# Two prompt layers of a diffusion backbone: down projection by token group, each group's norms placed between the other group's matmuls

### What does this kernel compute?

```python
def trunk_layer(x, cond, layer, common, mix, ctx_kv):
    m = silu(cond) @ mod_w + mod_b
    sh1, sc1, g1, sh2, sc2, g2 = split(m, 6)
    h = rms_norm(x, norm_g[0]) * (1 + sc1) + sh1
    mixed, kv = mixer(h)                       # layer 0: conv + diff. attention; layer 1: windowed GQA
    x = x + g1 * rms_norm(mixed, norm_g[1])    # "postnorm"
    h = rms_norm(x, norm_g[2]) * (1 + sc2) + sh2   # "prenorm"
    gate, up = split(h @ w_gu, 2)              # 1024 x 5632
    f = (silu(gate) * up) @ w_down             # 2816 x 1024
    x = x + g2 * rms_norm(f, norm_g[3])
    return x, kv
```

### What was edited?

- Down projection by group: all 8 chunks of group 0, then all 8 of group 1. Each `w_down` piece of the prompt layers is loaded twice, 16 loads a layer in place of 8, each used for 22 matmuls.
- In the prompt layers a norm's squares, sums and elementwise passes become generators (`chain`), and `weave` puts a given number of their steps after each chunk of the other group's matmuls. Squares of the projections' outputs are placed with the chunks themselves. The first three gate/up pieces run for group 0 alone, then for group 1.
- The prompt's `warm` fillers after the out-projections and after the down projections, and those ahead of layer 1, are gone (360 of the 660); those of the first norm and of the sample stay.
- The first four modulation pieces of layer 1 stand between the gate/up pieces of layer 0.
- In layer 0 the heads and the convolution of group 1 are normed between the out-projection's chunks of group 0.

```diff
-    def plan_rest(self, l):
+    def plan_rest(self, l, groups, mods=False):
...
+            if mods and i in MODS_AT:                      # (4, 6, 8, 10)
+                m = MODS_AT.index(i)
+                self.pieces.append((("mod", 1, m), [(8, 512, 0, 512, "modw1", m * 512, 512)]))
...
-        for c in range(8):
-            self.pieces.append((("dn", l, c), [(JC, 128, 0, 128, "w_down%d" % l, c * 128, 128)]))
+        for g in groups:
+            for c in range(8):
+                self.pieces.append((("dn", l, g, c), [(JC, 128, 0, 128, "w_down%d" % l, c * 128, 128)]))
...
+    def chain(self, l, nG, g, rn, mver, xver, nxt):
+        bk = None
+        for c in range(8):
+            self.xadd(l, nG, g, c, rn, mver, xver)
+            if nxt is not None:
+                q = self.square_x(xver, g, c)
+                yield
+                if c == 0:
+                    bk = self.bank(6 + g)
+                self.sum_in(bk, q, c)
+            yield
+        if nxt is not None:
+            l2, nA, nB, hver, hfree = nxt
+            rn2 = self.rstd(bk)
+            yield
+            for c in range(8):
+                self.hmake(l2, nA, nB, g, c, rn2, xver, hver, hfree)
+                if c % 2 == 1:
+                    yield
+    def weave(self, main, *sides):
+        for _ in main:
+            for side, n in sides:
+                for _ in range(n):
+                    next(side, None)
...
+    def down_group(self, l, g, ver, xchain):
+        bk = self.bank(6 + g)
+        q = None
+        for c in range(8):
+            w = self.piece(("dn", l, g, c))
+            self.add("toM", w=w, nk=JC, cc=0, src="big", g=g, W=512, c=c, bk=self.bank(), mver=ver + "f", h=(ver, g) if c == 0 else None,
+                     wfirst=True, wlast=True)
+            if q is not None:
+                self.sum_in(bk, q, c - 1)
+            q = self.square_m(ver + "f", g, c)
+            yield
+        self.sum_in(bk, q, 7)
+        xchain.append(self.rstd(bk))
+    def prompt_rest(self, l, ver, ready, nxt):
+        self.set_rr(range(6))
+        b0, b1 = self.piece(("out", l, 0)), self.piece(("out", l, 1))
+        r = []
+        self.weave(self.out_group(l, 0, b0, b1, ver + "o", ver + "b", r), (ready, 2))
+        self.rest(ready)
+        self.add("pemark", name=ver + "_out0")
+        ch0 = self.chain(l, 2, 0, r[0], ver + "o", ver + "m", (l, 4, 3, ver + "h", ver + "_out0"))
+        self.weave(self.out_group(l, 1, b0, b1, ver + "o", ver + "b", r), (ch0, 2))
+        self.add("pemark", name=ver + "_out1")
+        self.rest(ch0)
+        ch1 = self.chain(l, 2, 1, r[1], ver + "o", ver + "m", (l, 4, 3, ver + "h", ver + "_out1"))
+        ws = [self.piece(("gu", l, i)) for i in range(3)]
+        self.weave(self.gu_alone(ws, 0, ver, ver + "_out1"), (ch1, 4))
+        self.rest(ch1)
+        for g in self.gu_alone(ws, 1, ver, None):
+            pass
+        for g in self.gu_both(l, ver, l == 0):
+            pass
+        self.add("pemark", name=ver + "_gu")
+        f = []
+        for _ in self.down_group(l, 0, ver, f):
+            pass
+        ch0 = self.chain(l, 5, 0, f[0], ver + "f", ver + "x", nxt)
+        self.weave(self.down_group(l, 1, ver, f), (ch0, 3))
+        self.add("pemark", name=ver + "_ffn")
+        self.rest(ch0)
+        return self.chain(l, 5, 1, f[1], ver + "f", ver + "x", nxt)
...
+        for _ in self.heads_ready(0):
+            pass
+        return self.prompt_rest(0, "p0", self.heads_ready(1), (1, 1, 0, "p1a", "p0_gu"))
...
+        self.weave(self.proj1(ws, 0), (ch1, 2))
+        self.rest(ch1)
+        for _ in self.proj1(ws, 1):
+            pass
...
             elif k == "rstd":
+                e.wait_ge(act_done.handle, act_done.n)
                 full(s.bk)
```

More of the change, by code:

```diff
@@ L24 @@
 N_TA, N_TD, N_SQ, N_P, N_STG, N_XB, N_RS = 3, 3, 4, 6, 2, 2, 2
+MODS_AT = (4, 6, 8, 10)
 DGRP = ((0, 8), (8, 16), (16, 24), (24, 31))
@@ L157, in sumsq, with square, square_m, square_x @@
         for i, (t, c, col, ev) in enumerate(srcs):
-            self.add("sq", t=t, c=c, col=col, W=W, ev=ev, bk=bk, first=i == 0, last=i == len(srcs) - 1, sq=self.n("sq"))
-        return bk
+            q = self.square(t, c, col, W, ev)
+            self.add("sqm", W=W, bk=bk, first=i == 0, last=i == len(srcs) - 1, sq=q)
+        return bk
+    def square(self, t, c, col, W, ev):
+        q = self.n("sq")
+        self.add("sqa", t=t, c=c, col=col, W=W, ev=ev, sq=q)
+        return q
+    def square_m(self, mver, g, c):
+        return self.square("M", c, g * 512, 512, ("M", mver, g, c))
+    def square_x(self, xver, g, c):
+        return self.square("x", c, g * 512, 512, ("x", xver, g, c))
+    def sum_in(self, bk, q, c):
+        self.add("sqm", W=512, bk=bk, first=c == 0, last=c == 7, sq=q)
+    def rstd(self, bk):
+        rn = self.n("rn")
+        self.add("rstd", bk=bk, W=512, scale=1.0 / 1024.0, rn=rn)
+        return rn
+    def xadd(self, l, nG, g, c, rn, mver, xver):
+        self.add("xadd", l=l, nG=nG, ci=0, g=g, c=c, W=512, x0=0, rn=rn, mver=mver, xver=xver, td=self.n("td"), mod=c == 0, last=c == 7)
+    def hmake(self, l, nA, nB, g, c, rn, xver, hver, hfree):
+        self.add("hmake", l=l, nA=nA, nB=nB, ci=0, t="x", c=c, s0=g * 512, d0=g * 512, W=512, rn=rn, td=self.n("td"), ev=("x", xver, g, c),
+                 hver=hver, g=g, hfree=hfree if c == 0 else None, mod=c == 0, last=c == 7)
+    def chain(self, l, nG, g, rn, mver, xver, nxt):
[22 more added lines that the diff above has]
+                    next(side, None)
+    def rest(self, side):
+        for _ in side:
+            pass
     def warm(self, n):
@@ L218, in ffn @@
         for c in range(8):
-            w = self.piece(("dn", l, c))
+            w = self.piece(("dn", l, 0, c))
             for gi, (g, W) in enumerate(groups):
@@ L225, in ffn, with out_group @@
             self.postnorm(l, ci, 5, g, W, xoff, ver + "f", ver + "x")
+    def out_group(self, l, g, b0, b1, mver, hver, xchain):
+        bk = self.bank(6 + g)
+        q = None
+        for c in range(8):
+            w = b0 if c < 4 else b1
+            self.add("toM", w=w, nk=8, cc=c % 4, src="hT", g=g, W=512, c=c, bk=self.bank(), mver=mver, h=(hver, g) if c == 0 else None,
+                     wfirst=g == 0 and c % 4 == 0, wlast=g == 1 and c % 4 == 3)
+            if q is not None:
+                self.sum_in(bk, q, c - 1)
+            q = self.square_m(mver, g, c)
+            yield
+        self.sum_in(bk, q, 7)
+        xchain.append(self.rstd(bk))
@@ new lines, in gu_step, with gu_alone @@
+    def gu_step(self, w, i, jj, g, ver, first, wfirst, wlast, big_free):
+        self.add("gu", w=w, j=i * 2 + jj, jj=jj, g=g, W=512, bg=self.bank(), bu=self.bank(), ta=self.n("ta"), ver=ver,
+                 h=(ver + "h", g) if first else None, wfirst=wfirst, wlast=wlast, big_free=big_free if first and g == 0 else None)
+    def gu_alone(self, ws, g, ver, big_free):
+        for i, w in enumerate(ws):
+            for jj in range(2):
+                self.gu_step(w, i, jj, g, ver, i == 0 and jj == 0, jj == 0 and g == 0, jj == 1 and g == 1, big_free)
+                yield
@@ new lines, in gu_both @@
+    def gu_both(self, l, ver, mods):
+        mbk = None
+        for i in range(3, 11):
+            if mods and i in MODS_AT:
+                m = MODS_AT.index(i)
+                if m == 0:
+                    mbk = self.bank(6)
+                self.mod_piece(1, m, mbk, m == 0)
+                if m == 3:
+                    self.mod_end(1, 0, mbk)
+            w = self.piece(("gu", l, i))
+            for jj in range(2):
+                for g in range(2):
+                    self.gu_step(w, i, jj, g, ver, False, jj == 0 and g == 0, jj == 1 and g == 1, None)
+                    yield
@@ L285, in prompt0, with heads_ready, subln1 @@
         self.set_rr(range(8))
[L286 to L295, removed]
+        for _ in self.heads_ready(0):
+            pass
+        return self.prompt_rest(0, "p0", self.heads_ready(1), (1, 1, 0, "p1a", "p0_gu"))
+    def heads_ready(self, g):
+        yield from self.convln(g, "p0")
+        for h in range(4):
+            self.subln1(h, g, "p0", "p0_hfree")
+            yield
     def subln(self, g, ver, hfree):
         for h in range(4):
[L299 to L302, removed]
+            self.subln1(h, g, ver, hfree)
+    def subln1(self, h, g, ver, hfree):
+        bk = self.sumsq([("M", 4 + h, g * 512, ("attM", ver, g, h))], 512)
+        rn = self.n("rn")
+        self.add("rstd", bk=bk, W=512, scale=1.0 / 128.0, rn=rn)
+        self.add("subln", h=h, g=g, rn=rn, td=self.n("td"), ver=ver, hfree=hfree if h == 0 else None)
     def convln(self, g, ver):
@@ L307, in convln @@
             self.add("csum", c=c, g=g, xb=self.n("xb"), bk=b1, ver=ver)
+        yield
         for c in range(4):
-            self.add("sq", t="M", c=c, col=g * 512, W=512, ev=("convM", ver, g, c), bk=b2, first=c == 0, last=c == 3, sq=self.n("sq"))
```

(46 more changed lines are left out.)

### Where does the old version spend its time?

One profiled execution on the slowest core, in us unless ns is written; L12 is line 12 of the kernel. 1 busy time (PEld: TensorE's weight loads), 2 busy tenths in 40 slices (PEclk: granted clock), 3 DMA queues, 4 the chain that ended last, 5 costly groups with the idle time before them and its releaser, 6 DMA issues.

```text
span 1870.5 us, 23637 instructions; the slowest of 8 cores (1851.1 to 1870.5 us)
## 1 busy us (share of the span) xinstructions
PE 1539.3 (82%) x7972; PEld 722.9 (39%) x7972; DVE 499.5 (27%) x854; ACT 691.6 (37%) x1235; POOL 190.1 (10%) x210
## 2 busy tenths in 40 slices
PE   0795875899999786998899999788786899787756
PEld 0343651334444333443344444233221344255544
DVE  0312334342110421224312201543213310352201
ACT  1423347531111353775511113543445511355201
POOL 1000000001111010000011011000000122300111
PEclk9997886899999988558899999899887899899889
DMA  9765460225657586461356577644000499952899
GB/s 186 91 98 123 73 91 0 31 38 69 88 54 76 84 82 113 68 91 23 46 68 79 65 73 100 211 85 68 1 1 0 51 139 126 112 80 30 99 132 112
DMA packets 273203, 147.70 MB, mean 79 GB/s; under 512 B 115776, under 2 KB 262720, under 8 KB 273088
## 3 DMA queue, kind: packets, MB, share of 16 engines
q0 software_dynamic: 256992, 122.11, 54.6%
q1 hardware_dynamic: 16096, 24.07, 4.1%
HBM read 256.73 MB, written 11.53 MB: 143 GB/s over the span
## 4 chain that ended last, share of the span: by engine, by line
PE 67%; DMA 13%; ACT 8%; issue 6%; DVE 5%; SPq 0%; ACTq 0%; DVEq 0%; POOL 0%; POOLq 0%
PE ps L708 43%; PE ps L738 3%; PE ps L833 3%; DMA s_wb<-w_down 3%; PE ps L732 3%; PE ps L913 3%; DMA s_wb<-w_gu 3%; DVE s_td L1150 2%; DMA s_wb<-modw 2%; PE ps L844 2%; PE ps L916 2%; ACT s_sqr L948 2%; PE ps L885 2%; PE ps L856 1%; DMA k0T<-s_stg 1%
## 5 line engine op out<-in xcount | busy, mean ns | idle before, releaser
L708 PE MATMUL ps<-s_hT,s_wb 128*128 128x512 bf16 (+2 forms) x3264 | 663.9, 365 | 37.2 <-DMA s_wb<-w_gu 24.9
L708 PEld LDWEIGHTS ps<-s_hT,s_wb 128*128 128x128 bf16 x3264 | 319.1, 100 | 377.5 <-issue 51.5
L708 PE MATMUL ps<-s_big,s_wb 128*128 128x512 bf16 (+1 forms) x1056 | 218.7, 371 | 20.8 <-DMA s_wb<-w_down 20.6
L973 ACT ACTIVATE s_ta<-ps 128x512 f32<-128x512 f32 (+1 forms) x132 | 74.1, 562 | 364.6 <-PE ps L708 364.5
L732 PE MATMUL ps<-s_sqr,s_ones 128*128 128x512 bf16 (+2 forms) x240 | 99.8, 454 | 113.5 <-ACT s_sqr L948 105.1
L1163 DVE TENSOR_TENSOR s_big<-s_ta,ps 128x512 bf16<-128x512 f32 (+1 forms) x132 | 85.0, 644 | 371.0 <-PE ps L708 357.3
L738 PE MATMUL ps<-s_mask1t,s_ones 128*128 128x512 bf16 x660 | 168.7, 418 | 0.0
L1150 DVE SCALAR_TENSOR_TENSOR s_td<-s_M,s_mpar,s_rstd 128x512 f32<-128x512 f32 (+1 forms) x96 | 67.4, 702 | 377.3 <-ACT s_rstd L956 377.3
L1014 ACT ACTIVATE s_p<-ps 128x512 bf16<-128x512 f32 x224 | 126.3, 596 | 84.1 <-PE ps L856 68.7
L708 PEld LDWEIGHTS ps<-s_big,s_wb 128*128 128x128 bf16 x1056 | 105.7, 101 | 133.3 <-issue 26.8
L1331 POOL DMA_DIRECT2D s_wb<-w_gu x88 | 76.9, 878 | 780.7 <-PE ps L708 757.9
(11 more groups left out here) (118 smaller groups left out, 1150.3 us busy)
## 6 DMA issues: line engine op xcount, KB each, us to landing
s_wb<-w_gu POOLq DMA_DIRECT2D x88, 512.0 KB, 8.7
s_wb<-modw POOLq DMA_DIRECT2D x24, 1024.0 KB, 9.6
s_wb<-w_down POOLq DMA_DIRECT2D x32, 704.0 KB, 8.9
s_wb<-w_out POOLq DMA_DIRECT2D x8, 1024.0 KB, 9.3
s_wb<-w_in POOLq DMA_DIRECT2D x6, 1024.0 KB, 9.9
s_xT<-xp SPq DMA_DIRECT2D x2, 2048.0 KB, 32.7
s_wb<-w_in POOLq DMA_DIRECT2D x8, 512.0 KB, 12.7
s_wb<-w_qkv POOLq DMA_DIRECT2D x4, 1024.0 KB, 15.9
```

The costliest lines, as they stand in the source:

```text
L708: ins = e.matmul(out, a, b, start=i == 0, stop=i == len(pairs) - 1)
L973: e.activation(out=ta_t[:, s.ta % N_TA, 0:s.W], in_=banks[s.bg[0]][:, 0:s.W], func=AF.Silu).then_inc(*act_done.up())
```

### What were the times without the change?

| | |
|---|---|
| time, median of 3 runs | 1869.69 us (1867.58 to 2046.34) |
| profiled execution | 1872.19 us; span of its slowest core 1870.5 us |
| spans of the 8 cores | 1851.1 to 1870.5 us |
| PE (TensorE matmul) busy | 1539.3 us, 82% |
| PE, `warm` matmuls (L738), x660 | 168.7 us |
| ACT (ScalarE), DVE (VectorE) busy | 691.6 us (37%), 499.5 us (27%) |
| chain that ended last | PE 67%, DMA 13%, ACT 8%, issue 6%, DVE 5% |
| 16 DMA engines, software queue (weights) | 122.11 MB, 54.6% of the span |

### Did it help?

Change in run time: +3.3%.

The changed kernel took 1930.92 us (median of 4 runs, 1928.38 to 1932.18), where the kernel before took 1869.69. The ratio is 1.0332, with a 95% interval of 1.0307 to 1.0356: slower by 3.3%. The profiled execution's cores span 1905.6 to 1930.6 us, all of them longer than any core before.

The account below looks back on a forecast made before the run. Norm stretches in which TensorE waits for ScalarE and VectorE set the end. Savings of 60, 37, 16 and 8 us made -121; loads cost 30: net -91, or 1779, put at 1774 us for possible extra overlap, range 1740 to 1812.

Parts of the forecast that it names:

- The step that failed: Out-projections with their norms, prompt layers: some 50 us a layer where it was 81, 30 saved, 60 in all.
- The heads: Layer 0's heads: group 1's gain only 8 us from the weave, as their sums follow one another.
- Between the layers: Passage from layer 0 to layer 1: about 19 of 56.5 us stay, 37 saved.
- The doubled loads: Down projection by group: sixteen loads a layer, fourteen late at 1.1 us each, cost 15 us a layer, 30 in all.
- The end of the prompt: Last prompt matmul into the sample: one group's postnorm, about 16 us of 64.2, goes.
- The missing fillers: Norm stretches: fillers, most of TensorE's busy time there, vanish as norms move behind matmuls; no separate size given.
- The rival: Doubled loads saturate HBM, down pieces wait about 5 us, woven sums stall TensorE: about 1875 us; slower, chance 0.02.

### Why was the prediction wrong?

The forecast was 1774 us with a range of 1740 to 1812, faster by over 2% at 0.92; the kernel took 1930.9, 3.3% slower.

**The main cause** is the place of the woven sums in TensorE's order. Each norm sum stands right behind a chunk of the other group, and its square stands on ScalarE behind that chunk's eviction and square. So each chunk of the out-projection took 4.24 us where its ten matmuls need 2.17, and the gate/up steps waited 3.2 and 1.1 us more each. With nothing changed but the sums placed two chunks later (and 8 buffers for squares in place of 4), the round fell to 2.16 us and the kernel from 1930.9 to 1860.0 us, 1.1% faster than before the change. From the end of layer 0's attention to layer 1's down projection the mean of the cores fell from 858 to 769 us. This is over half of the miss, not all of it: the forecast had 718 us there (808 before, less 90), so 51 us stay open, of which the terms below tell a part.

**The step that failed** is the estimate of 50 us a layer for both out-projections with their norms, where it was 81. The forecast said that a woven sum still waits for its square, took the pace of the norm alone, 1.46 us a chunk, set it beside the 1.7 us of eight matmuls, and let the two run side by side. They ran in series: matmuls, eviction, square, square, sum. In layer 1, on one core, both out-projections with their norms took 98.6 us where they had taken 81, and 58.9 us with the sums placed two chunks later; only then were they near the 50 of the forecast. In layer 0 the stretch from the end of attention to the down projection, heads and gate/up included, went from 276.9 to 312.2 us, of which the four modulation pieces among gate/up are about 4.

**The heads** were to gain 8 us from the weave. They gained nothing: with the sums placed later, putting the norms of both groups' heads back ahead of the out-projection made the stretch up to layer 0's down projection 5.0 us shorter (274.5 to 269.5 us). The change also norms the convolution ahead of the heads, which the forecast had no term for: with heads and convolution of both groups ahead of the out-projection this stretch took 50.8 us on one core where it had taken 42.5.

**Between the layers** 37 us were to be saved, against 15 us for the loads of layer 0's down projection. On one core, down and the first projections took 170.6 us before and 169.0 after: the down projection alone went from 74 to 103 us, with 6.2 us of waits for weights and 12.2 for squares.

**The doubled loads** were priced at 30 us, 15 a layer. The size was about right, its place wrong. With the sums placed later, loading only one of 22 row blocks of each piece for group 1 (which leaves that projection out as a computation) gave back 37 us of the kernel's time (2.0 points of ratio), 21 of them from layer 1's down to the sample and 6.5 from layer 0's down to layer 1's; the rest is spread over stages without such loads, so 27 us is what the stages show, at the least: waits for group 0's pieces remain under this edit. In the changed kernel itself the same edit gave back only the 17 us at layer 1's end: in layer 0's down TensorE still waited 6.5 us for group 0's pieces and 10.8 us for squares.

**The end of the prompt**, from layer 1's down to the sample, was to gain 16 us, as group 0's last norm runs during group 1's down, and to lose 15 to the loads. It lost 10 in all. The early norm also releases the sample's first load and group 0's stores, which now share the DMA engines with the doubled loads. These are the transfers of that stretch after the change (KB each, median us to landing):

```profile
s_wb<-w_down POOLq DMA_DIRECT2D x5, 704.0 KB, 19.4
s_M<-xsa SPq DMA_DIRECT2D x1, 2048.0 KB, 15.4
yT<-s_xT SPq DMA_DIRECT2D x8, 256.0 KB, 13.9
```

and this is TensorE's timeline there:

```profile
1192.19 4.91 PE L862 MATMUL ps<-s_big,s_wb 128*128 128x512 bf16 x22 [2.20 <-DMA s_wb<-w_down]
...
1205.04 6.34 PE L862 MATMUL ps<-s_big,s_wb 128*128 128x512 bf16 x21 [7.73 <-DMA s_wb<-w_down]
...
1215.85 7.75 PE L862 MATMUL ps<-s_big,s_wb 128*128 128x512 bf16 x22 [4.25 <-DMA s_wb<-w_down]
```

The five pieces land in 19.4 us (median) there, against a median of 11.6 over the kernel. After the change the sample's load was issued at 1189.8 us on this core, with group 1's down still running; before, it was issued 20 us after the last down matmul (1165.8 against 1145.4). With group 1's loads cut to one row block the sample's load came as early (1192.8), TensorE waited for no piece of `w_down` behind it, and the stretch took 122 us on the mean of the cores, 7 less than before: even then the gain is under half of what was counted. No run delayed the sample's load instead, so its own share of the loss is not shown.

**The missing fillers** were counted as pure gain. They had helped to keep the clock: without them the granted clock averaged 0.78 of full speed in layer 0's gate/up steps with woven sums, and with fillers put into the waits 0.94. These fillers gave back 18 us up to layer 1's down, and of the kernel's time 0.65 points of ratio (1.0267 against 1.0332, with intervals that just touch); the rounds themselves stayed as long (4.23 us).

**The rival** named in the forecast had woven sums stalling TensorE, but only together with loads that wait 5 us a piece, and ended at 1875 us with a chance of 0.02 for slower by over 2%. The stalls were enough almost alone: with the loads of group 1 cut to one row block, and some 12 us of waits for weights left on one core, the kernel was still 2.2% slower than before.

Two smaller edits of the change were not tried alone: the prompt's matmuls from the out-projection on use six PSUM banks in turn where they had eight, and ScalarE waits for its own earlier work ahead of each norm's Ln. Both stood unchanged in the kernel with the later sums, so they are not what it won back.

### What carries over to other kernels?

When work of one group is woven into another's, draw one round of the loop over all engines: if an engine's next instruction needs something that another engine makes behind this round's own results, the round is the sum of the parts, and no average of busy time shows it. Put the consumer one or two rounds behind its producer, with the buffers that this takes; here that was worth 70 us (4.4 points of ratio) in a handful of lines. A transfer that an earlier result releases is also part of the change: look at what it will share the DMA engines with.

### What did the runs show of the hardware that was not expected?

- A 704 KB load with conversion from f32 landed in 8.9 us (median before), 11.6 us (after) and 19.4 us (median of five) while a 2 MB load and eight stores of 256 KB ran. The Trainium skill's "DMA: Bandwidth & Descriptors", section "Anatomy of one DMA — SWDGE (gpsimd) path", fits a DMA as 2.0 us plus its bytes at 436 GB/s, which as an estimate gives 3.7 us for these bytes; with all eight cores loading, the shortest of the 256 loads of `w_down` before took 7.3 us and the shortest of the 384 after 7.4, and the measurement decides.
- The granted clock fell in a stretch whose waits were a few microseconds each: in layer 1's gate/up steps with woven sums TensorE waited 3.18 and 1.08 us a step, the granted clock averaged 0.72 over the stretch, and 16 matmuls took 6.34 us, where 16 took 3.61 us with the sums placed two chunks later. The two levels are 1.2 and 2.4 GHz; such a step is a mixture of both.
